# A hybrid RG-LRU and mLSTM decoder block: merge groups one gap on, masked scores first, branch sum on VectorE

## The chip, the cores and the metric

The kernel runs on the 8 cores of one Trainium2 chip. Each core takes two of the sixteen sequences and all weights; the cores do not talk to each other. The metric is the device time of the slowest core in microseconds.

## What is computed

The block normalises x, projects it with one wide matrix, runs two token mixers side by side and merges them (reference, cut):

```python
xn = rms_norm(x, g_pre)
proj = einsum("bsd,de->bse", xn, w_in)   # r_x r_z m_x m_z m_o m_i m_f gate_r gate_m
u = causal_dwconv(r_x, ...)              # RG-LRU: gates from u, then a scan over time
h_r = rg_lru(u, headwise(u, rg_w_a) + rg_b_a, headwise(u, rg_w_x) + rg_b_x, rg_lambda)
y_r = h_r * silu(r_z)
c = silu(causal_dwconv(m_x, ...))        # mLSTM: chunks of 128 tokens, 4 heads of 256
h_m = mlstm_chunkwise(q(c), k(c), v(m_x), i_pre, logf)
h_m = headnorm(sigmoid(m_o) * h_m) * ml_norm_g + ml_skip * c
y_m = h_m * silu(m_z)
y = sigmoid(gate_r) * (y_r @ w_branch_r) + sigmoid(gate_m) * (y_m @ w_branch_m)
out = x + rms_norm(y @ w_out, g_post)
```

x is 16 x 2048 x 1024, all in float32 outside; matmuls run in bf16.

## The kernel before

A core has 4096 tokens, cut into 8 tiles t of 512. Each tile has four pairs P = 4t + h, one for each mLSTM head and the two 128-channel blocks that go with it, so there are 32 pairs. A pair has four sub-chunks of 128 tokens. Every engine has its own hand-written program: one loop over P, in which calls stand in a fixed order, with places `gap(P, 0)` to `gap(P, 10)` between them. The merge of tile t-1 (32 groups of eight matmuls, in the order of `merge_order`: gr, br, gm, then gr, bm, br, gm for each j, and bm7 last) and its output projection (eight halves, "o") are laid into the gaps of tile t by the tables `GAPS_MERGE` (L32) and `GAPS_OUT` (L33). `item` on each engine does its part of a group:

- TensorE: eight matmuls of 512 columns (`merge_gate` L522, `merge_branch` L536, `out_half` L546).
- ScalarE: tanh of gr and gm (L855), square with row sum of an output half (L867).
- VectorE: (tanh + 1) x branch for br into t1m (L1191), for bm into y2 (L1193). A br product waits until the sum before it is done (`y_up`).
- GpSimd: the sum t1m + y2 into yT (L1452), and the scale of an output row (L1463).

The other steps that the change touches:

- `step_a` multiplies the score tile s by the causal mask into smT (TensorE L485, VectorE L1105); `step_b` reads smT (TensorE L511, then L515; VectorE L1129). `outer` (L500) and `state` (L1122, or L1117 for a first chunk) update the head's memory, `state_read` (ScalarE L843) hands it to TensorE.
- `rg_input` (L1064) is the RG-LRU's product of gate and input; `r_conv` (L1058) its convolution.
- The head path of pair P-1 runs in pair P: `heads_scale` (ScalarE L798) writes hn; from pair 8 to 30 SyncE transposes it by DMA (`heads_turn` L1629), in the others TensorE does (`heads_back` L454); `heads_out` on VectorE (L1166, L1169, L1181) makes ymT, which bm of the tile reads.
- In h=3 VectorE prepares the mLSTM gates of the next tile: `gate_scan` (L1012 to L1016), `gate_peaks` (L1021), `gate_shift` (L1026 to L1033), `gate_diagonal`; ScalarE's `gate_exp` waits for gate_shift.
- `out_scale` (L1212) and `out_sum` (L1221) finish output rows; `rows_out` stores them, `rows_in` loads rows of x (512 KB each).

SyncE issues nearly all DMAs in one queue in program order: `feed_h` (projection weights) and `feed_g` (merge and output weights) into rings of 8 slots of 256 KB, each load waiting until TensorE has left the slot. `gap` on SyncE feeds one merge weight for each group and four after output half (3, 0); at the start of a tile `feed_g(4)` loads four more. PSUM has eight banks: two belong to `outer`, the other six go round in the order of TensorE's fills, so a group waits until the fill six places before it has been emptied.

## Time and profile before

| | |
|---|---|
| time, median of 3 runs | 1517.99 us (1515.33 to 1521.65) |
| the profiled execution | 1517.85 us, span of its slowest core 1516.2 us |
| cores | 1490.5 to 1516.2 us, granted TensorE clock 0.987 to 0.993 |
| TensorE / VectorE / ScalarE / GpSimd busy | 1406.8 / 1013.7 / 993.5 / 433.1 us |
| DMA | 261.11 MB, mean 172 GB/s |

In the profile PE is TensorE, DVE VectorE, ACT ScalarE, POOL GpSimd, SP SyncE (SPq its queue of DMA issues); times are microseconds, "mean ns" nanoseconds; L12 is line 12 of the kernel. Idle time before an instruction is shown in brackets with what released it. PEclk is the granted clock as a share of full speed.

### The profile page before, as it was taken

The page shows a single profiled execution, that of the slowest core. Times are in us where ns is not written, and L with a number is a line of the kernel's source. Part 1 is how long each engine was busy: PE and PEld are TensorE (multiplying, and loading weights), DVE is VectorE, ACT ScalarE, POOL GpSimd, SP SyncE. Part 2 cuts the span into 40 slices and gives each one's busy share as a digit, 9 for nine tenths or more (in the row PEclk, how much of TensorE's full clock was granted, in tenths as well). Part 3 has the DMA queues.
Part 4 walks back from the last instruction along what each step waited for, and adds up shares of the span by engine and source line. Part 5 has one row for each costly group of instructions (what it writes and reads, how often), then busy time and mean ns, then how long its engine had stood idle before and what let it go on. Part 6 is the DMA issues. An engine that isn't in the chain of part 4 may idle for free.

```text
span 1516.2 us, 23780 instructions; the slowest of 8 cores (1490.5 to 1516.2 us)
## 1 busy us (share of the span) xinstructions
PE 1406.8 (93%) x7656; PEld 730.7 (48%) x7656; DVE 1013.7 (67%) x1851; ACT 993.5 (66%) x1663; POOL 433.1 (29%) x765
## 2 busy tenths in 40 slices
PE   4878899989999999999999999999999999999897
PEld 2444455544555454554455444554445545554443
DVE  2666766677665866768676785668767687666623
ACT  4877677675677766677676666767667776665512
POOL 4532334332222323212332222223232133222112
PEclk9999999999999999999999999999999999999999
DMA  9976599873976467563965538654676637555273
GB/s 181 224 170 137 94 259 230 186 194 117 259 182 166 138 185 200 157 183 97 252 174 142 183 112 236 180 163 137 170 214 166 181 111 216 140 134 165 90 235 127
DMA packets 190250, 261.11 MB, mean 172 GB/s; under 512 B 84016, under 2 KB 84528, under 8 KB 190128
## 3 DMA queue, kind: packets, MB, share of 16 engines
q1 hardware_dynamic: 177360, 236.44, 53.9%
q0 software_dynamic: 12768, 23.15, 10.7%
q8 instruction: 63, 1.03, 0.3%
q14 instruction: 59, 0.48, 0.1%
HBM read 227.36 MB, written 37.75 MB: 175 GB/s over the span
## 4 chain that ended last, share of the span: by engine, by line
PE 69%; DMA 9%; ACT 8%; DVE 6%; issue 4%; POOL 2%; SPq 1%; DVEq 0%; POOLq 0%; ACTq 0%
PE ps L354 24%; PE ps L522 13%; PE ps L536 13%; PE ps L546 5%; DMA s_hT<-s_hn 4%; PE ps L475 3%; DMA s_ringG<-wbf 3%; PE ps L413 3%; ACT s_hn L798 2%; PE ps L515 1%; DVE s_c L1166 1%; PE ps L500 1%; PE ps L434 1%; PE ps L423 1%; DMA s_xt<-x 1%
## 5 line engine op out<-in xcount | busy, mean ns | idle before, releaser
L354 PE MATMUL ps<-s_xnT,s_ringH 128*128 128x512 bf16 x2048 | 474.2, 380 | 4.4 <-DVE s_to_ L1129 3.4
L354 PEld LDWEIGHTS ps<-s_xnT,s_ringH 128*128 128x128 bf16 x2048 | 198.7, 98 | 227.7 <-DVE s_to_ L1129 6.5
L522 PE MATMUL ps<-s_xnT,s_ringG 128*128 128x512 bf16 x1024 | 240.2, 379 | 6.9 <-DMA s_ringG<-wbf 6.9
L1452 POOL TENSOR_TENSOR s_yT<-s_ty 128x512 bf16<-128x512 f32 x64 | 92.5, 1445 | 383.4 <-DVE s_ty L1193 383.3
L1058 DVE SCALAR_TENSOR_TENSOR s_u<-s_rxf,s_pv,s_u 128x512 f32<-128x512 f32 x192 | 160.3, 836 | 4.6
L855 ACT ACTIVATE s_trm<-ps 128x512 f32<-128x512 f32 x128 | 76.3, 596 | 124.9 <-PE ps L522 119.8
L522 PEld LDWEIGHTS ps<-s_xnT,s_ringG 128*128 128x128 bf16 x1024 | 99.8, 98 | 119.8 <-issue 10.7
L536 PE MATMUL ps<-s_ymT,s_ringG 128*128 128x512 bf16 x512 | 123.8, 382 | 11.7 <-DVE s_ymT L1181 8.5
L475 PE MATMUL ps<-s_ringH,s_xnT 128*128 128x256 bf16 x1024 | 127.9, 280 | 1.2 <-DMA s_ringH<-wbig 1.1
L782 ACT ACTIVATE s_szm<-ps 128x512 f32<-128x512 f32 x64 | 38.2, 597 | 133.6 <-PE ps L354 133.6
L546 PE MATMUL ps<-s_ringG,s_yT 128*128 128x512 bf16 x512 | 123.1, 389 | 1.0 <-POOL s_yT L1452 0.7
L536 PE MATMUL ps<-s_yrT,s_ringG 128*128 128x512 bf16 x512 | 122.1, 382 | 0.0
L475 PEld LDWEIGHTS ps<-s_ringH,s_xnT 128*128 128x128 bf16 x1024 | 101.8, 101 | 16.2 <-issue 1.6
L1418 POOL CAST s_ubf<-s_u 128x512 bf16<-128x512 f32 x64 | 39.3, 615 | 227.8 <-DVE s_u L1058 213.1
L1122 DVE SCALAR_TENSOR_TENSOR s_Cst<-s_Cst,s_gcol,ps 128x514 f32<-128x514 f32 x112 | 83.2, 743 | 20.1 <-PE ps L500 12.0
L843 ACT ACTIVATE s_Cbf<-s_Cst,s_gcol 128x514 bf16<-128x514 f32 x120 | 87.2, 727 | 5.4 <-DVE s_Cst L1122 3.9
L777 ACT ACTIVATE ps<-ps 128x512 f32<-128x512 f32 x64 | 37.3, 582 | 77.6 <-PE ps L354 77.3
L1193 DVE SCALAR_TENSOR_TENSOR s_ty<-s_trm,ps 128x512 f32<-128x512 f32 x64 | 44.0, 687 | 65.2 <-PE ps L536 64.9
L536 PEld LDWEIGHTS ps<-s_ymT,s_ringG 128*128 128x128 bf16 x512 | 50.2, 98 | 69.7 <-DVE s_ymT L1181 11.9
L1105 DVE TENSOR_TENSOR s_smT<-ps,s_maskT 128x128 bf16<-128x128 f32 x128 | 36.4, 284 | 66.4 <-PE ps L485 66.3
L546 PEld LDWEIGHTS ps<-s_ringG,s_yT 128*128 128x128 bf16 x512 | 50.1, 100 | 58.5 <-issue 6.4
L536 PEld LDWEIGHTS ps<-s_yrT,s_ringG 128*128 128x128 bf16 x512 | 50.2, 98 | 55.4 <-issue 1.3
(144 smaller groups left out, 2479.5 us busy)
## 6 DMA issues: line engine op xcount, KB each, us to landing
s_ringH<-wbf SPq DMA_DIRECT2D x280, 256.0 KB, 3.0
s_ringG<-wbf SPq DMA_DIRECT2D x280, 256.0 KB, 3.4
s_xt<-x SPq DMA_DIRECT2D x64, 512.0 KB, 5.3
out<-s_xt SPq DMA_DIRECT2D x32, 512.0 KB, 3.3
s_ringH<-wbig POOLq DMA_DIRECT2D x40, 256.0 KB, 7.7
wbf<-s_ringH SPq DMA_DIRECT2D x40, 256.0 KB, 6.6
s_ringG<-wbig POOLq DMA_DIRECT2D x40, 256.0 KB, 8.7
wbf<-s_ringG SPq DMA_DIRECT2D x40, 256.0 KB, 8.3
```

The lines of the kernel that those rows point to most:

```text
L354: i = E.do(e.matmul(bank(b), ringH[:, s, k, :], xnT[:, tb, k, :], start=k == 0, stop=k == KC - 1))
L413: i = E.do(e.matmul(bank(b), dgM[:, c, jj, :], mxb[:, e2, jj:jj + T], start=jj == 0, stop=jj == 3))
L475: i = E.do(e.matmul(bank(b)[:, s2 * 256:(s2 + 1) * 256].rearrange("p (a c) -> p a c", a=2), xnT[:, tb, k, t0:t0 + 128], ringH[:, s:s + 2, ...
L522: i = E.do(e.matmul(bank(b), ringG[:, s, k, :], xnT[:, it[1] % 3, k, :], start=k == 0, stop=k == KC - 1))
L536: i = E.do(e.matmul(bank(b), ringG[:, s, k, :], y[:, t % 2, k, :], start=k == 0, stop=k == KC - 1))
L546: i = E.do(e.matmul(bank(b).rearrange("p (a c) -> p a c", a=4), yT[:, k, sub * 128:(sub + 1) * 128], ringG[:, s - 3:s + 1, k, :], start=k ...
L843: E.do(e.activation(Cbf[:, sub % 2, :, 0:257], Cst[:, h, :, 0:257], AF.Copy, scale=gcol[:, t % 2, 32 + sub * 4 + h:33 + sub * 4 + h])).the ...
L855: E.do(e.activation(trm[:, g, :], bank(b), AF.Tanh, scale=0.5)).then_inc(emptied[b], 1)
L1058: E.do(e.scalar_tensor_tensor(u32[:, p2, :], rxf[:, p2, jj:jj + T], pv[:, PV_RCW + jj, c:c + 1], u32[:, p2, :], ALU.mult, ALU.add)).then_i ...
L1122: E.do(e.scalar_tensor_tensor(Cst[:, h, :, 0:257], Cst[:, h, :, 0:257], gcol[:, t % 2, 32 + sub * 4 + h:33 + sub * 4 + h], dc, ALU.mult, A ...
L1193: E.do(e.scalar_tensor_tensor(y2, trm[:, 1, :], 1.0, bank(b), ALU.add, ALU.mult)).then_inc(emptied[b], 1)
L1452: E.do(e.tensor_tensor(yT[:, j, :], t1m, y2, ALU.add)).then_inc(sem("y_up"), 1)
```

## The change

Each merge group is done one gap later: gr0 moves from gap 0 to gap 1 of h=0, and so on; bm7 moves from gap 10 of h=2 to gap 0 of h=3. The first output half moves from gap 2 to gap 3 of h=3, the second from 3 to 4; the other six stay. The sum of the branches is made by VectorE right behind the bm product. On ScalarE, heads_scale stands before gap 0 in h=0. On VectorE the mask of sub-chunk 0 comes before rg_input 0 (in tile 0 its state too); heads_out stands behind the mask of sub-chunk 1 in h=0 and in gap 5 in the other pairs; gate_shift (and in pairs 3 and 7 the scans) stand behind the first steps of sub-chunk 0; in the last pair the mask of sub-chunk 3 comes before out_scale. On SyncE heads_turn stands before gap 1 in h=0, the row load x(t+1, 1) behind gap 3 instead of gap 0, the row load x(t+2, 0) in front of the last weight loads of h=3 instead of behind them, and in the tail four merge weights are fed before the two row stores.

```diff
--- before.py
+++ after.py
@@ -29,8 +29,8 @@
 PV_RCW = 8
 PV_MCW = 12
 NPV = 16
-GAPS_MERGE = [(0, g) for g in range(11)] + [(1, g) for g in range(11)] + [(2, g) for g in range(11) if g != 4]
-GAPS_OUT = (2, 3, 5, 6, 7, 8, 9, 10)
+GAPS_MERGE = [(0, g) for g in range(1, 11)] + [(1, g) for g in range(11)] + [(2, g) for g in range(11) if g != 4] + [(3, 0)]
+GAPS_OUT = (3, 4, 5, 6, 7, 8, 9, 10)
 GAP_IF = 4


@@ -897,11 +897,13 @@
             queries(P)
             keys(P)
             state_read(P, 0)
+            if h == 0 and heads_by_dma(P - 1):
+                heads_scale(P - 1)
             gap(P, 0)
             rg_tanh(P, 0)
             gap(P, 1)
             rg_tanh(P, 1)
-            if heads_by_dma(P - 1):
+            if h != 0 and heads_by_dma(P - 1):
                 heads_scale(P - 1)
             if P == 0:
                 values(P)
@@ -1191,6 +1193,10 @@
                     E.do(e.scalar_tensor_tensor(t1m, trm[:, 0, :], 1.0, bank(b), ALU.add, ALU.mult)).then_inc(emptied[b], 1)
                 else:
                     E.do(e.scalar_tensor_tensor(y2, trm[:, 1, :], 1.0, bank(b), ALU.add, ALU.mult)).then_inc(emptied[b], 1)
+                    if t > 0:
+                        look(E, ("o", t - 1, 3, 1))
+                    after(E, it)
+                    E.do(e.tensor_tensor(yT[:, j, :], t1m, y2, ALU.add)).then_inc(sem("y_up"), 1)

         def gap(P, g):
             for it in GAP[(P, g)]:
@@ -1242,26 +1248,32 @@
                 x_turn(t + 1, 2 * h - 1)
             if P > 0 and not heads_by_dma(P - 1):
                 heads_out(P - 1)
-            if more and h == 3:
+            if more and h == 3 and heads_by_dma(P - 1):
                 gate_scan(t + 1)
                 gate_peaks(t + 1)
-                gate_shift(t + 1)
             gap(P, 1)
-            rg_input(P, 0)
             if P == 0:
+                rg_input(P, 0)
                 gate_columns(0)
             step_a(P, 0)
             if P < 4:
                 state(P, 0)
+            if P > 0:
+                rg_input(P, 0)
             rg_input(P, 1)
+            if more and h == 3 and not heads_by_dma(P - 1):
+                gate_scan(t + 1)
+                gate_peaks(t + 1)
             gap(P, 2)
             if P >= 4:
                 state(P, 0)
             step_b(P, 0)
-            if heads_by_dma(P - 1):
-                heads_out(P - 1)
+            if more and h == 3:
+                gate_shift(t + 1)
             gap(P, 3)
             step_a(P, 1)
+            if h == 0 and heads_by_dma(P - 1):
+                heads_out(P - 1)
             state(P, 1)
             gap(P, 4)
             if outs:
@@ -1270,6 +1282,8 @@
             if more and h == 3:
                 gate_diagonal(t + 1)
             gap(P, 5)
+            if h != 0 and heads_by_dma(P - 1):
+                heads_out(P - 1)
             if outs:
                 out_sum(t - 1, 0)
             gap(P, 6)
@@ -1289,13 +1303,15 @@
             gap(P, 8)
             if more and h < 2:
                 x_turn(t + 1, 2 * h)
+            if Q == NP:
+                step_a(P, 3)
             if outs:
                 out_scale(t - 1, 2)
             if t > 0:
                 rg_out(P, 1)
             if Q < NP:
                 mx_copy(Q, 0)
-            step_a(P, 3)
+                step_a(P, 3)
             state(P, 3)
             if Q < NP:
                 mx_copy(Q, 1)
@@ -1444,13 +1460,7 @@
             E.do(e.tensor_tensor(rs4[:], epsv[:], neghalf[:], ALU.pow)).then_inc(sem("rs4_up"), 1)

         def item(it):
-            if it[0] == "bm":
-                _b, t, j = it
-                after(E, it)
-                if t > 0:
-                    look(E, ("o", t - 1, 3, 1))
-                E.do(e.tensor_tensor(yT[:, j, :], t1m, y2, ALU.add)).then_inc(sem("y_up"), 1)
-            elif it[0] == "o" and it[3] == 1:
+            if it[0] == "o" and it[3] == 1:
                 _o, t, sub, _h = it
                 i = 4 * t + sub
                 s = sub % 2
@@ -1548,8 +1558,6 @@
                 u_cast(Q, 1)
             feed_h()
             gap(P, 10)
-        for j in range(8):
-            item(("bm", NT - 1, j))
         for sub in range(NSUB):
             item(("o", NT - 1, sub, 1))

@@ -1654,14 +1662,14 @@
             if h == 0 and t > 1:
                 feed_g(4)
             gap(P, 0)
+            if h == 0 and heads_by_dma(P - 1):
+                heads_turn(P - 1)
             if P == 0:
                 rows_in(("x", 1, 0))
-            if h == 0:
-                rows_in(("x", t + 1, 1))
             if P == 0:
                 e.dma_start(out=gpost_bc[:], in_=gpost_d.partition_broadcast(128)).then_inc(sem("gpost_in"), 16)
             gap(P, 1)
-            if heads_by_dma(P - 1):
+            if h != 0 and heads_by_dma(P - 1):
                 heads_turn(P - 1)
             if t > 1 and h == 0:
                 rows_out(t - 2, 2)
@@ -1669,6 +1677,8 @@
             if t > 1 and h == 0:
                 rows_out(t - 2, 3)
             gap(P, 3)
+            if h == 0:
+                rows_in(("x", t + 1, 1))
             feed_h(2)
             gap(P, 4)
             if h == 2 and t > 0:
@@ -1692,6 +1702,8 @@
                 rows_in(("r", t - 1, 2))
             if prev:
                 rows_out(t - 1, 1)
+            if h == 3:
+                rows_in(("x", t + 2, 0))
             feed_h()
             if Q < NP:
                 feed_h(2)
@@ -1699,8 +1711,6 @@
             gap(P, 9)
             if h == 2 and t > 0:
                 rows_in(("r", t - 1, 3))
-            if h == 3:
-                rows_in(("x", t + 2, 0))
             if h == 0:
                 rows_in(("x", t + 1, 2))
             feed_h()
@@ -1709,9 +1719,10 @@
                 rows_turn(t + 1, 2 * h + 1)
             if h == 0:
                 rows_in(("x", t + 1, 3))
+        feed_g(4)
         rows_out(NT - 2, 2)
         rows_out(NT - 2, 3)
-        feed_g(16)
+        feed_g(12)
         for sub in range(NSUB):
             rows_in(("r", NT - 1, sub))
         feed_g(28)
```

## Rows read from the trace of the kernel before

**Rows 1.** The page, busy time: engine, us, share of the span, instructions.

```profile
PE 1406.8 (93%) x7656; PEld 730.7 (48%) x7656; DVE 1013.7 (67%) x1851; ACT 993.5 (66%) x1663; POOL 433.1 (29%) x765
```

**Rows 2.** TensorE's waits: line, releaser, us in total, times, longest.

```profile
PE ps L511 <- DVE s_smT L1105: 34.2, 23, 4.4
...
PE ps L536 <- DVE s_ymT L1181: 8.5, 8, 2.4
...
PE ps L522 <- DMA s_ringG<-wbf: 6.9, 5, 1.9
```

**Rows 3.** Windows: us; PE, PEld, DVE, ACT, POOL busy; PEclk; DMA; GB/s.

```profile
551.95:599.18 47.23, 43.57 (x235) 22.39 (x234) 31.20 (x57) 31.81 (x52) 15.93 (x25) 1.00 0.81 235
...
599.18:642.25 43.07, 43.07 (x236) 22.53 (x234) 29.90 (x53) 31.41 (x51) 10.97 (x17) 1.00 0.66 164
...
686.05:729.46 43.41, 40.36 (x222) 21.05 (x221) 36.33 (x67) 29.87 (x56) 10.64 (x23) 1.00 0.38 102
...
1394.08:1433.52 39.44, 33.20 (x172) 16.94 (x171) 24.18 (x48) 24.62 (x47) 6.45 (x13) 0.91 0.21 64
...
927.40:932.60 5.20, 5.20 (x18) 2.03 (x17) 2.40 (x6) 0.73 (x1) 1.53 (x3) 0.67 0.79 274
```

**Rows 4.** Groups of instructions by line: busy us, mean ns, idle before.

```profile
L1452 POOL TENSOR_TENSOR s_yT<-s_ty 128x512 bf16<-128x512 f32 x64 | 92.5, 1445 | 383.4 <-DVE s_ty L1193 383.3
...
L1181 DVE TENSOR_TENSOR s_ymT<-s_c,s_szm 128x512 bf16<-128x512 f32 x64 | 42.7, 708 | 0.0
```

**Rows 5.** In order of time, start us, us: P12, P12, P16, P20.

```profile
561.25 2.07 ACT L798 ACTIVATE s_hn<-s_to_,s_nmr,s_rs 128x256 bf16<-128x256 f32 x4
...
568.93 1.42 DVE L1166 SCALAR_TENSOR_TENSOR s_c<-s_hT,s_pv,s_c 128x512 f32<-128x512 bf16 x2 [2.97 <-DMA s_hT<-s_hn]
...
748.05 0.39 PE L536 MATMUL ps<-s_ymT,s_ringG 128*128 128x512 bf16 x1 [2.35 <-DVE s_ymT L1181]
...
926.17 0.39 PE L536 MATMUL ps<-s_ymT,s_ringG 128*128 128x512 bf16 x1 [2.34 <-DVE s_ymT L1181]
```

**Rows 6.** In order of time: gr0 in P12 and P28, then its weights.

```profile
555.73 1.89 PE L522 MATMUL ps<-s_xnT,s_ringG 128*128 128x512 bf16 x8 [1.88 <-DMA s_ringG<-wbf]
...
1266.05 1.89 PE L522 MATMUL ps<-s_xnT,s_ringG 128*128 128x512 bf16 x8
...
548.46 1.85 SPq L1591 DMA_DIRECT2D s_ringG<-wbf  x4
...
1260.11 2.05 SPq L1591 DMA_DIRECT2D s_ringG<-wbf  x4
```

**Rows 7.** In order of time, P15: TensorE at step_b, then VectorE.

```profile
694.54 0.28 PE L511 MATMUL ps<-s_wva,s_smT 128*128 128x257 bf16 x1 [1.28 <-DVE s_smT L1105]
...
700.23 0.28 PE L511 MATMUL ps<-s_wva,s_smT 128*128 128x257 bf16 x1 [1.30 <-DVE s_smT L1105]
...
686.33 0.69 DVE L1193 SCALAR_TENSOR_TENSOR s_ty<-s_trm,ps 128x512 f32<-128x512 f32 x1 [0.86 <-PE ps L536]
...
687.08 2.37 DVE L1012 TENSOR_TENSOR_SCAN s_gB<-s_gl,s_Bc 4x512 f32<-4x512 f32 x1
...
694.22 0.27 DVE L1105 TENSOR_TENSOR s_smT<-ps,s_maskT 128x128 bf16<-128x128 f32 x1
```

**Rows 8.** In order of time: TensorE in P30, P7, P31, tail; then SyncE.

```profile
1366.73 0.28 PE L511 MATMUL ps<-s_wva,s_smT 128*128 128x257 bf16 x1 [2.13 <-DVE s_smT L1105]
...
339.76 0.28 PE L511 MATMUL ps<-s_wva,s_smT 128*128 128x257 bf16 x1 [4.25 <-DVE s_smT L1105]
...
1408.22 0.28 PE L511 MATMUL ps<-s_wva,s_smT 128*128 128x257 bf16 x1 [2.79 <-DVE s_smT L1105]
...
1426.43 0.39 PE L511 MATMUL ps<-s_wva,s_smT 128*128 128x257 bf16 x1 [2.84 <-DVE s_smT L1105]
...
1443.75 3.33 PE L536 MATMUL ps<-s_ymT,s_ringG 128*128 128x512 bf16 x8 [2.60 <-DMA s_ringG<-wbf]
...
1438.65 20.87 SPq L1591 DMA_DIRECT2D s_ringG<-wbf  x16
```

## Prediction

> **What bounds the kernel now.** I read the busy shares first, then TensorE's waits, then the span cut at each pair's first value matmul, then the lists in order of time. TensorE is busy for 93% of the span and VectorE for 67% [rows 1], so only time in which TensorE stands still, or runs at half clock, can be won. Its waits [rows 2] have few causes: the masked score tile (L1105, 34.2 us in 23 waits), the last chunks of ymT (8.5 us, nearly all in the first pair of a tile), and gate weights still on their way (6.9 us). I call the four pairs of a tile h=0 to h=3. A pair with eleven merge groups and no wait, P13, takes 43.07 us; P12, with the same groups, 47.23; P15, with eight output halves and no merge group, 43.41; the last pair, P31, 39.44 [rows 3]. So h=0 gives away about 4 us and h=3, whose matmuls alone are some 40 us, about 3. The second loss is the clock. After a stop of 2.34 us in P20 [rows 5] the next 5.2 us had a granted clock of 0.67 [rows 3], part of it at the lower of the two levels (1.2 of 2.4 GHz): 0.33 of 5.2 us, 1.7 us, is what a half-clock stretch costs. A stop of 2.35 us in P16 [rows 5] fell in a pair no longer than P12, without such a stretch, so stops of some 2.4 us bring it sometimes.
>
> **The branch sum on VectorE.** It removes 64 GpSimd additions of 1445 ns and adds 64 VectorE ones. Nearest row: L1181, two f32 inputs and a bf16 output of the same shape, 708 ns [rows 4]. That is 45 us more VectorE work, 1014 to 1059, or 70% of the span. In mid-tile the next pair's matmuls hide it: VectorE is busy for 29.9 of P13's 43.1 us [rows 3]. The price is only paid where TensorE waits for VectorE right behind a bm group, which is the start of h=3 (below). At the very end the sum of j=7 is on the path, and 0.7 us replace 1.4.
>
> **h=0: the head path first.** In P12 ScalarE starts the four normalisations at 561.25, S+9.3 from the pair's start S=551.95, and VectorE waits 2.97 us for the transpose, until S+17.0 [rows 5]. bm0's last chunks therefore wait. After the change heads_scale stands ahead of the gate tanhs. Values, queries and the state read end at S+4.0 (the row at 561.25 less the tanhs, by the same durations), so hn is ready at S+6.1. SyncE still has keys_turn and four weight loads ahead (until about S+6.7), so the transpose lands at about S+12.5. bm0 moves past one step_b only (0.33 us), because every group moved by a gap. VectorE now masks s1 first, then does heads_out (2.7 us): done by S+16, needed at S+18. The ymT waits go: eight in four pairs, 8.5 us [rows 2], the longest being those of P16 and P20, and P20's half clock, 1.7. That is 10.2 us. The cost is that ra0's tanh now ends at S+6.5, and with six rotating banks the out gates' bank is the one ra0 leaves. TensorE asks for it at S+5.8 in P12, at S+4.9 in P16 and S+4.5 where no weight is late. I take 1.0 us in four pairs, 4.0 together, and 2.0 in P28. Bounds: 0 to 2 us each.
>
> **Late weights.** gr0 waits in the first pair of five tiles, 6.9 us together [rows 2], P12's being 1.88 [rows 6]. Its group starts 0.4 us later in order (behind one pair of gate matmuls), which takes that much off: 2.1 us. The row load of tile t+2 goes from behind these four weight loads to in front of them. P28 is the row that bears on it: no such load exists there, the weights were issued just as far ahead of the pair (1260.11, S-4.2; P12 548.46, S-3.5), and gr0 did not wait [rows 6]. So a 512 KB load issued behind does slow them. In front it is mostly done when they start, but delays their issue by 0.6 us. I take zero, with bounds of +1.2 us and -2.2 us each (512 KB at the 235 GB/s of P12 [rows 3]).
> The Trainium skill, DMA: Bandwidth & Descriptors (Queues, rings and completion order), says that each DMA engine consumes one queue's descriptors in ring order. By that rule alone the load behind would be harmless and the load in front would cost its whole time; P28 against P12 speaks against the first half.
>
> **h=3: what is put in front of the mask.** Before, VectorE did the scans and gate_shift ahead of rg_input and the mask, and step_b0 started at 694.54, S+8.5, step_b1 after another 1.30 us wait [rows 7]. After, gap 0 holds bm7: TensorE runs it until S+3.5, VectorE does its product and sum until S+5.2, and only then come the two scans and the product between (3.4 to 4.2 us by 687.08 and its followers), then the mask: step_b0 at S+8.9. TensorE is there at S+6.4 and stands for 2.5 us. The output half that covered part of this has moved behind. In return step_b1 has 1.7 us more cover and does not wait. gate_shift now delays gate_exp and the output squares on ScalarE; then heads_out (2.7 us) stands ahead of out_sum 0 and of out_scale 1, which frees the bank of o20: I find 1.2 us of wait there. Stalls are 3.0 before and 3.7 after, less a queries wait of 0.5 which bm7 covers. A stop of 2.5 us can bring half clock (1.7 us), part of which the bank wait absorbs. I take -0.5 us in each of five tiles, -2.5. Bounds: +1.2 (no bank wait) to -3 each.
>
> **The other pairs.** h=2: six of L1105's 23 waits [rows 2], at step_b1, the longest 2.13 us in P30 [rows 8], 4.7 us together, because heads_out stood before it; in gap 5 it is behind: +4.7. P7: 4.25 us [rows 8] and half clock become 1.5 plus a wait of 3.7 for the state copy behind the scans: +0.2. P3: the mask leaves the scans behind it, but step_b1 then waits for them: +1.8. Together +2.0.
>
> **P31 and the tail.** P31 has no scans. Its two waits of 2.79 and 2.84 us [rows 8] and the half clock behind them (twice 1.7) come to 9 us. bm7 covers the first; step_a3 ahead of out_scale shortens the second to 0.5; a new wait of 2.7 us at step_b2 (heads_out and out_sum 0 ahead of its mask) and perhaps half clock remain: +4.9. In the tail bm0 waits 2.60 us, its load issued at 1438.65 behind a row store that waits for out_sum [rows 8], and the group runs in 3.33 us for 1.89. With feed_g(4) in front both go, +4.0; the head path is then due within 0.3 us of it. The last sum gives +0.6.
>
> **Sum** against the profiled execution (1517.85 us, span 1516.2; the median is 1517.99, so the same scale): 10.2 - 4.0 - 2.0 + 2.1 - 2.5 + 4.7 + 2.0 + 4.9 + 4.0 + 0.6 = 20.0. 1517.9 less 20 gives 1498; I say 1497.
>
> **Rivals.**
> 1. h=3 costs more: each stop brings a half-clock stretch that nothing absorbs, and the bank wait stays: 3 us in five tiles. 1512. For it: the tail's bm0, after a stop of 2.60 us, took 3.33 us for eight matmuls where P28's gr0 took 1.89 [rows 6, 8]. Against it: P16's 2.35 us had no such stretch.
> 2. The row load in front holds the weights back by its whole time, 2.2 us in five tiles: 1508. For it: the DMA engines are busy for 0.81 of P12 [rows 3]. Against it: P28. The skill's ring-order rule (same page) would give this time.
> 3. Better: no bank wait in h=0 or h=3, and weights in time: 4.0 + 2.0 + 6 + 3 us. 1483.
> 4. Slower than before: the scans behind bm7. It is one chain on VectorE in h=3: bm7, sum, scans, mask, shift, output scales, heads_out, out_sum, and out_sum 1 releases the store and with it the next tile's weights. If the chain ends 4 us later than I count, step_b0, o20 and gr0 each wait for it, with half clock: 6 us in five tiles, 1528. It decides once h=3 and h=0 together lose over 4 us a tile more than I count.
> 5. It does not do what it says: the waits move, and nothing is won. 1518.
>
> **How the numbers follow.** Forecast (1489 to 1505) 0.55, rival 1 0.13, rival 2 0.12, rival 3 0.10, rival 4 0.07, rival 5 0.03. A measurement of this kernel tells about 0.5% (7.6 us) from no change. Faster: forecast, 2 and 3, 0.77; same: 1 and 5, 0.16; slower 0.07. The range goes from rival 3 to rival 1: 1482 to 1513.
>
> **What would show it.** Right: no ymT wait in h=0, none for the mask in h=2, one stop of some 2.5 us at step_b0 in h=3 with the VectorE row before it a scan, a short wait in h=0 for ra0's tanh, the bm0 wait in the tail gone, VectorE at about 1059 us. Wrong: gr0 waits over 3 us; granted clock below 0.9 in every h=3; waits of TensorE for the branch sum; or P12 not shorter than 45.5 us, which is its 47.23 less the group that left.

## The result and the profile after

The changed kernel takes 1502.61 us, the median of four executions, beside 1517.76 for the kernel before on the same chip. The ratio is 0.9896, with a 95% interval of 0.9874 to 0.9918: about 1% faster, 15 us, where 20 were forecast. The profiled execution took 1502.65 us, and its slowest core 1501.1. (The ratios, and the times given for the experiments, leave out executions in which the cores of one die or of both ran at a lower clock; one of the four here was such, and the median of the other three is 1502.56 us.)

The page, its head and the busy times, and under it the waits of TensorE on the slowest core (7): instruction, what it waited for, us in total, times, longest.

```profile
span 1501.1 us, 23757 instructions; the slowest of 8 cores (1488.4 to 1501.1 us)
PE 1408.0 (94%) x7656; PEld 732.7 (49%) x7656; DVE 1037.8 (69%) x1915; ACT 995.3 (66%) x1663; POOL 347.5 (23%) x701
```

```profile
PE ps L511 <- DVE s_smT L1107: 20.6, 10, 4.9
PE ps L522 <- DMA s_ringG<-wbf: 8.7, 6, 2.7
PE ps L475 <- ACT s_tr L755: 3.7, 3, 2.0
```

Against [rows 2]: the mask cost 34.2 us in 23 waits and now costs 20.6 in 10; the waits for ymT (8.5 us) are gone; those for gr0's weights have grown from 6.9 us; and there is a new one, for the bank that ra0's gate tanh (L755) empties. The same three groups on core 5, a faster one:

```profile
PE ps L511 <- DVE s_smT L1107: 21.1, 10, 4.9
PE ps L475 <- ACT s_tr L755: 7.7, 5, 2.0
PE ps L522 <- DMA s_ringG<-wbf: 1.7, 1, 1.7
```

The two cores run the same program. Where one waits for weights the other waits for the bank, and the sums are 12.4 and 9.4 us. That is the first lead: two waits that stand for each other.

The span cut at the pairs' first value matmuls (length, busy times of the five engines, granted clock, DMA share, GB/s), for P12, P13, P15, P16, P20, P28, P31 and the tail:

```profile
549.42:595.08 45.66, 43.00 (x228) 22.05 (x227) 32.05 (x58) 31.75 (x52) 12.07 (x21) 0.96 0.92 236
595.08:638.17 43.09, 43.09 (x236) 22.56 (x235) 30.26 (x57) 31.67 (x51) 8.72 (x19) 1.00 0.65 165
681.44:727.18 45.74, 43.49 (x230) 22.38 (x228) 35.21 (x68) 30.60 (x57) 9.53 (x22) 0.96 0.34 100
727.18:772.40 45.22, 43.28 (x228) 22.08 (x227) 32.53 (x59) 31.13 (x51) 11.83 (x21) 0.96 0.84 236
904.80:948.56 43.76, 41.89 (x230) 21.90 (x228) 32.79 (x59) 31.52 (x52) 11.60 (x21) 1.00 0.81 237
1256.58:1301.80 45.22, 43.19 (x228) 22.41 (x227) 30.91 (x57) 27.72 (x46) 9.83 (x17) 0.96 0.70 192
1386.22:1422.71 36.49, 33.06 (x180) 17.34 (x179) 25.03 (x50) 25.93 (x50) 6.42 (x14) 0.95 0.28 74
1422.71:1501.10 78.39, 70.00 (x328) 31.55 (x328) 32.45 (x43) 17.02 (x36) 8.77 (x14) 0.97 0.59 194
```

P12 went from 47.23 us to 45.66 [rows 3], but it lost a merge group, which is 1.73 us of matmuls (from the start of one group to the start of the next); net it did not gain on this core. P28 took 43.07 us before (1264.31 to 1307.38) and takes 45.22 with a group less. P15 went from 43.41 to 45.74 with a group more, P31 from 39.44 to 36.49 with a group more.

Two places where this time goes, in order of time (start us, us). First h=0: gr0 and, in P28, the out gate that wants ra0's bank.

```profile
554.41 3.38 PE L522 MATMUL ps<-s_xnT,s_ringG 128*128 128x512 bf16 x8 [2.66 <-DMA s_ringG<-wbf]
...
1263.20 2.85 PE L475 MATMUL ps<-s_ringH,s_xnT 128*128 128x256 bf16 x16 [2.03 <-ACT s_tr L755]
1265.84 2.68 PE L536 MATMUL ps<-s_yrT,s_ringG 128*128 128x512 bf16 x8
```

A group of eight takes 1.89 us at the full clock [rows 6]; behind these two stops groups take 3.38 and 2.68, so both brought half clock with them (0.96 is the granted clock of P12 and of P28). Second the start of h=3 in P15, TensorE and then VectorE:

```profile
690.32 0.28 PE L511 MATMUL ps<-s_wva,s_smT 128*128 128x257 bf16 x1 [2.25 <-DVE s_smT L1107]
690.44 0.49 PE L515 MATMUL ps<-s_Cbf,s_qT 128*128 128x257 bf16 x2
690.94 3.38 PE L546 MATMUL ps<-s_ringG,s_yT 128*128 128x512 bf16 x8
...
685.18 0.69 DVE L1195 SCALAR_TENSOR_TENSOR s_ty<-s_trm,ps 128x512 f32<-128x512 f32 x1 [3.94 <-PE ps L536]
685.91 0.69 DVE L1199 TENSOR_TENSOR s_yT<-s_ty 128x512 bf16<-128x512 f32 x1
...
686.66 1.27 DVE L1014 TENSOR_TENSOR_SCAN s_gB<-s_gl,s_Bc 4x512 f32<-4x512 f32 x1
...
690.01 0.25 DVE L1107 TENSOR_TENSOR s_smT<-ps,s_maskT 128x128 bf16<-128x128 f32 x1
```

VectorE is idle for 3.94 us, then does bm7's product and sum, the scans, and only then the mask, at S+8.6. TensorE stands for 2.25 us and runs the next group at half clock.

### The profile page after: what moved, and what is told of

Same layout as the page of the kernel before. It is cut to its first block, busy times and chain, and to the rows that moved or that the text cites. A ratio compares the mean times of both kernels' runs of the same rounds, so it can differ in the third digit from the quotient of the medians.

```text
span 1501.1 us, 23757 instructions; the slowest of 8 cores (1488.4 to 1501.1 us)
## 1 busy us (share of the span) xinstructions
PE 1408.0 (94%) x7656; PEld 732.7 (49%) x7656; DVE 1037.8 (69%) x1915; ACT 995.3 (66%) x1663; POOL 347.5 (23%) x701
## 4 chain that ended last, share of the span: by engine, by line
PE 78%; DMA 6%; ACT 5%; DVE 4%; issue 3%; POOL 2%; SPq 1%; POOLq 0%; DVEq 0%; ACTq 0%
PE ps L354 25%; PE ps L522 15%; PE ps L536 15%; PE ps L475 6%; PE ps L546 6%; PE ps L413 3%; DMA s_ringG<-wbf 2%; PE ps L515 2%; PE ps L500 2%; DMA s_ringH<-wbig 1%; PE ps L423 1%; PE ps L434 1%; DMA s_xt<-x 1%; ACT s_hn L798 1%; PE ps L511 1%
## 5 line engine op out<-in xcount | busy, mean ns | idle before, releaser
L522 PE MATMUL ps<-s_xnT,s_ringG 128*128 128x512 bf16 x1024 | 244.0, 383 | 8.8 <-DMA s_ringG<-wbf 8.7
L522 PEld LDWEIGHTS ps<-s_xnT,s_ringG 128*128 128x128 bf16 x1024 | 100.1, 98 | 123.2 <-issue 13.1
L1060 DVE SCALAR_TENSOR_TENSOR s_u<-s_rxf,s_pv,s_u 128x512 f32<-128x512 f32 x192 | 157.0, 818 | 4.6
L546 PE MATMUL ps<-s_ringG,s_yT 128*128 128x512 bf16 x512 | 124.6, 392 | 1.6 <-DMA s_ringG<-wbf 0.8
L475 PEld LDWEIGHTS ps<-s_ringH,s_xnT 128*128 128x128 bf16 x1024 | 100.4, 100 | 21.3 <-ACT s_tr L755 4.5
L1195 DVE SCALAR_TENSOR_TENSOR s_ty<-s_trm,ps 128x512 f32<-128x512 f32 x64 | 44.0, 687 | 84.7 <-PE ps L536 84.3
L1131 DVE SCALAR_TENSOR_TENSOR s_to_<-s_to_,ps 128x257 f32<-128x257 f32 x128 | 53.5, 418 | 38.0 <-PE ps L515 36.7
L546 PEld LDWEIGHTS ps<-s_ringG,s_yT 128*128 128x128 bf16 x512 | 50.2, 100 | 60.1 <-issue 8.8
L1387 POOL TENSOR_SCALAR s_ms<-s_ss 128x1 f32<-128x1 f32 x32 | 11.3, 354 | 289.8 <-ACT s_xs L706 289.5
```

Source lines behind the costliest of these rows:

```text
L475: i = E.do(e.matmul(bank(b)[:, s2 * 256:(s2 + 1) * 256].rearrange("p (a c) -> p a c", a=2), xnT[:, tb, k, t0:t0 + 128], ringH[:, s:s + 2, ...
L522: i = E.do(e.matmul(bank(b), ringG[:, s, k, :], xnT[:, it[1] % 3, k, :], start=k == 0, stop=k == KC - 1))
L546: i = E.do(e.matmul(bank(b).rearrange("p (a c) -> p a c", a=4), yT[:, k, sub * 128:(sub + 1) * 128], ringG[:, s - 3:s + 1, k, :], start=k ...
L1060: E.do(e.scalar_tensor_tensor(u32[:, p2, :], rxf[:, p2, jj:jj + T], pv[:, PV_RCW + jj, c:c + 1], u32[:, p2, :], ALU.mult, ALU.add)).then_i ...
L1131: E.do(e.scalar_tensor_tensor(to_[:, sub, 0:257], to_[:, sub, 0:257], 1.0, bank(b)[:, 128:385], ALU.add, ALU.mult)).then_inc(emptied[b], 1)
L1195: E.do(e.scalar_tensor_tensor(y2, trm[:, 1, :], 1.0, bank(b), ALU.add, ALU.mult)).then_inc(emptied[b], 1)
```

## The eight cores side by side

The time is that of the slowest core, and which core that is changes from execution to execution. So I cut every core's span at its pair starts and took the mean of the eight, for the kernel before, the changed one and each experiment (us; "h=0" is P8 to P28, six pairs, "h=3" P11 to P27, five pairs; gr0 and bank are the waits of L522 for weights and of the out gate for ra0's tanh). Each row is one execution. The runs were made on several chips, each beside the kernel before on the same chip; so the ratios compare the times, and the stretches show where the time goes.

| kernel | ratio to before | h=0 | h=2 | h=3 | P31 to end | mean span | gr0 | bank |
|---|---|---|---|---|---|---|---|---|
| before | 1 | 275.3 | 264.0 | 217.3 | 118.4 | 1507.6 | 4.5 | 0 |
| changed | 0.9896 | 265.4 | 258.4 | 225.3 | 113.9 | 1493.0 | 5.0 | 5.6 |
| x_early | 0.9898 | 263.8 | 258.4 | 224.2 | 114.1 | 1490.4 | 3.2 | 6.8 |
| x_behind | 0.9909 | 265.8 | 258.4 | 225.1 | 114.4 | 1494.4 | 2.3 | 8.2 |
| heads_mid | 0.9879 | 257.4 | 258.4 | 225.3 | 113.9 | 1487.5 | 3.5 | 0 |
| heads_x | 0.9844 | 255.6 | 258.4 | 225.6 | 114.2 | 1486.1 | 1.8 | 0 |
| heads_undo | 0.9878 | 260.3 | 258.4 | 224.4 | 113.9 | 1488.4 | 3.6 | 0 |
| scans_first | 0.9955 | 265.7 | 258.4 | 230.1 | 113.9 | 1500.4 | 6.0 | 5.5 |
| scans_square | 0.9937 | 266.1 | 258.4 | 228.5 | 113.8 | 1497.9 | 6.7 | 4.1 |
| all_four | 0.9840 | 255.2 | 258.4 | 226.8 | 114.2 | 1485.9 | 1.5 | 0 |
| five_moves | 0.9756 | 255.4 | 258.4 | 211.1 | 114.9 | 1472.7 | 0.9 | 0 |
| sum_gpsimd | 0.9911 | 265.5 | 258.4 | 225.2 | 114.0 | 1494.4 | 3.6 | 6.5 |
| sum_alone | 1.0020 | 274.5 | 267.1 | 217.2 | 117.5 | 1509.5 | 3.2 | 0 |
| tail_old | 0.9903 | 266.3 | 258.4 | 224.8 | 115.7 | 1496.5 | 5.1 | 5.5 |

h=1 takes 259.1 to 259.4 us in all of them. The half widths of the ratios' intervals go from 0.0014 (five_moves) to 0.0038 (all_four), most are 0.002 to 0.003. Moving a merge group alone takes 1.73 us out of each h=0 pair and puts it into each h=3 pair and P31. With that taken off, the change gave, on the mean core: h=0 -0.5 us (275.3 - 265.4 - 6 x 1.73), h=2 +5.7, h=3 +0.6, P31 to the end +6.2, P0 to P7 +2.7, h=1 -0.1; together 14.6, the difference of the mean spans.

Two of these need care. The stretch P0 to P7 took 370.7 to 373.3 us in the five kernels whose code is the same up to there (changed, heads_mid, heads_undo, scans_first, tail_old; 373.4 in the kernel before), because P1 to P3 vary (P3 alone 37.5 to 38.8 us). What repeats in all five is a gain of 1.0 us in each of P4 and P5 and a loss of 0.15 in each of P6 and P7, 1.7 us together. And h=0 is a sum of unlike parts: P8 lost 1.4 us, P12 to P24 together gained 3.6, P28 lost 2.7.

## Experiments

**The row load.** x_early puts it ahead of the second row store, x_behind back behind the gate weights:

```diff
+            if h == 3:
+                rows_in(("x", t + 2, 0))
             if prev:
                 rows_out(t - 1, 1)
-            if h == 3:
-                rows_in(("x", t + 2, 0))
```

> The changed kernel with one step of SyncE moved: the row load of tile t+2 (512 KB) in h=3 is issued before the second row store instead of behind it. In P11 SyncE stands for 9 us at that store, waiting for VectorE's output sum, while the DMA engines are idle for the last 6 of them, so the load would be over before the gate weights are issued. Theory: the weights of gr0 are late because this load shares the DMA engines with them. Then the five gr0 waits of the changed kernel (0.95, 2.66, 1.94, 0.76, 1.30 us) shrink to under 1 us together, P12 and P16 lose their half-clock stretches as well (1.7 us each), and the time falls by 7 to 10 us, to 1493 to 1496. Rival: the eight weight loads of 256 KB each that are issued from S-2.9 on are late by themselves (SyncE's issue and the engines' rate), and the load in front of them takes nothing: waits within 1 us of those before, time within 2 us of 1502.6.

> The changed kernel with this same row load put back where the kernel before had it, behind the four gate weight loads (one gap later). The prediction took the move as worth nothing, between -1.2 and +2.2 us a tile. By the theory that what stands in front delays and what stands behind does not (ring order), gr0's waits fall from 7.6 us to about 2 and the time to about 1496. By the theory that a load behind slows the earlier weights as much, the waits stay near 7 us and the time within 2 us of 1502.6. If the load in front had been a gain, the time would rise to 1506 or more.

The intervals of both cover the changed kernel's ratio, 0.9896: 0.9898 [0.9878, 0.9917] and 0.9909 [0.9885, 0.9933]. The waits did move. gr0's fell from 5.0 us on the mean core to 3.2 and 2.3; the bank's rose from 5.6 to 6.8 and 8.2. The sums are 10.5, 10.0 and 10.5. On x_behind's slowest core:

```profile
PE ps L475 <- ACT s_tr L755: 8.4, 5, 2.0
...
PE ps L522 <- DMA s_ringG<-wbf: 1.7, 2, 0.9
```

So the theory (gr0's wait costs time) was wrong as put: if gr0 comes earlier, the out gate asks for ra0's bank earlier and waits for what was saved. The weights waited longer with the load in front (5.0) than behind (2.3), by 2.7 us in five tiles and not by the 11 that its whole time would be (2.2 us each, the prediction's bound). The Trainium skill, DMA: Bandwidth & Descriptors (Queues, rings and completion order), says that each DMA engine consumes one queue's descriptors in ring order. By that rule a load in front delays the weights and one behind does not; the sign here agrees with it. The size is rough: the other runs with the load at the changed kernel's place and the same code in h=3 waited 3.5 to 5.1 us, and the eight cores of x_behind 0 to 6.3.

**The normalisations behind the first gate tanh.** In h=0 on ScalarE:

```diff
-            if h == 0 and heads_by_dma(P - 1):
-                heads_scale(P - 1)
             gap(P, 0)
             rg_tanh(P, 0)
+            if h == 0 and heads_by_dma(P - 1):
+                heads_scale(P - 1)
             gap(P, 1)
```

> The changed kernel with ScalarE's four normalisations in h=0 one step later: behind the first gate tanh (which empties ra0's bank), ahead of the second. Theory: TensorE's waits for that bank (1.11 us in P20, 0.57 in P24, 2.03 in P28, with half clock behind it in P28) go, some 4 us and one or two half-clock stretches, and the head path, some 0.7 us later, is still in time for ymT: 1495 to 1498. Rival 1: the bank wait only passes to the next bank, since the second tanh is then behind the normalisations: time within 2 us of 1502.6. Rival 2: the transpose lands too late by that step and the ymT waits come back (1 us or more in h=0): 1503 to 1508.

> The changed kernel with both small moves of h=0 together: the row load before the second row store, and the four normalisations behind the first gate tanh. Averaged over the eight cores, the changed kernel waits 5.0 us for gr0's weights and 5.6 us for ra0's bank; the load moved alone leaves 3.2 and 6.8, put behind 2.3 and 8.2, the normalisations moved alone 3.5 and 0. Theory: the two waits stand for each other, since a late gr0 covers the tanh; so only both together empty h=0. Weights about 2 us, bank 0, the pairs P12, P16 and P28 at 42.0 us (their floor in the run with the normalisations moved), mean span 1485 to 1487 and time 1493 to 1496. Rival: the load's place is worth nothing once the bank is free in time, and this run repeats the one with the normalisations alone: weights 3.5 us, mean span 1487.5, time about 1499.

heads_mid: 1495.1 us, ratio 0.9879 [0.9855, 0.9904]. No wait for the bank is left on any core, none for ymT came back, and h=0 got 8.0 us shorter, more than the 5.6 of waits: gr0's waits were 1.5 us shorter too, and the half clock that had followed the bank wait in six cases (P20 on three cores, P28 on three, 1.7 us each, 1.3 on the mean core) went with it. By the ratios the time followed by only 2.6 us, and the intervals overlap: P0 to P7 took 2.6 us more in this execution, and on its slowest core gr0 still waited 6.9 us, where the mean core waited 3.5. heads_x is that with the load early: gr0 1.8 us, 0.9844 [0.9817, 0.9872]. Its mean span is as expected (1486.1). In h=0 the two together give 9.8 us and apart 1.6 and 8.0. "Only both together" was wrong: the bank's move does most of it. Of the 1.6 us, 1.1 lie in P8, which never waits for that bank; in P12 to P28, where both waits occur, the load's move gives 0.5 us by itself and 1.5 once the bank's wait is gone.

**The head path as before.** Only h=0's head path was put back on ScalarE, SyncE and VectorE; the merge groups stay one gap on:

```diff
-            if h == 0 and heads_by_dma(P - 1):
-                heads_scale(P - 1)
             gap(P, 0)
             rg_tanh(P, 0)
             gap(P, 1)
             rg_tanh(P, 1)
-            if h != 0 and heads_by_dma(P - 1):
+            if heads_by_dma(P - 1):
                 heads_scale(P - 1)
...
+            if h == 0 and heads_by_dma(P - 1):
+                heads_out(P - 1)
             gap(P, 3)
             step_a(P, 1)
-            if h == 0 and heads_by_dma(P - 1):
-                heads_out(P - 1)
...
             gap(P, 0)
-            if h == 0 and heads_by_dma(P - 1):
-                heads_turn(P - 1)
...
             gap(P, 1)
-            if h != 0 and heads_by_dma(P - 1):
+            if heads_by_dma(P - 1):
                 heads_turn(P - 1)
```

> The changed kernel with the head path of h=0 alone as before: normalisations behind both gate tanhs, the transpose issued one gap later, heads_out ahead of the second mask. Theory (the step of the prediction that gave 10.2 us less 6.0 for ra0's bank): the waits for ymT return, the waits for ra0's bank (5.6 us on the mean of the cores) go, and since bm0 now stands one gap further on than in the kernel before, only a part of the ymT waits returns: 3 to 8 us of them, time 1500 to 1508. Rival 1: the gap by which the merge groups moved is by itself enough cover, no ymT wait over 1 us: then moving the head path only cost, and the time falls to 1496 or less, as with the normalisations in the middle. Rival 2: all of it returns with half clock: 1510 or more.

1496.7 us, ratio 0.9878 [0.9861, 0.9894]. The time is at rival 1's bound, and its mechanism is what the trace shows: not one wait for ymT on any core, no wait for the bank, and h=0 5.0 us shorter than with the head path moved. P12 of core 5, which starts at S=553.23, ScalarE, VectorE and TensorE:

```profile
560.82 2.07 ACT L798 ACTIVATE s_hn<-s_to_,s_nmr,s_rs 128x256 bf16<-128x256 f32 x4
...
566.24 1.42 DVE L1166 SCALAR_TENSOR_TENSOR s_c<-s_hT,s_pv,s_c 128x512 f32<-128x512 bf16 x2 [0.53 <-DMA s_hT<-s_hn]
567.57 1.29 DVE L1181 TENSOR_TENSOR s_ymT<-s_c,s_szm 128x512 bf16<-128x512 f32 x2
...
569.46 1.89 PE L536 MATMUL ps<-s_ymT,s_ringG 128*128 128x512 bf16 x8
571.19 1.89 PE L536 MATMUL ps<-s_yrT,s_ringG 128*128 128x512 bf16 x8
```

hn starts at S+7.6 where it was S+9.3 [rows 5], in the same place of ScalarE's order. Before, the second pair of gate matmuls stood on TensorE behind gr0 and br0; now only gr0 is ahead of it, one group or 1.73 us less. And VectorE's wait for the transpose is 0.53 us for 2.97 [rows 5]. SyncE issued it at 562.96 here, 3.3 us before it landed. In the kernel before it took 5.4 us (563.38 to about 568.8), and a 512 KB row load had been issued 4.1 us ahead of it, which the change has put behind gap 3 and this run keeps there. SyncE in P12 of the kernel before:

```profile
559.29 0.44 SPq L1605 DMA_DIRECT2D s_xt<-x  x1
...
563.38 1.22 SPq L1629 DMA_TRANSPOSE s_hT<-s_hn  x1
```

P28 of the kernel before is the control that lay in its own trace. It has the head path and the groups in their old places, but there are no rows left to load, neither at this place nor behind gr0's weights:

```profile
1273.71 1.23 SPq L1629 DMA_TRANSPOSE s_hT<-s_hn  x1
...
1277.01 1.42 DVE L1166 SCALAR_TENSOR_TENSOR s_c<-s_hT,s_pv,s_c 128x512 f32<-128x512 bf16 x2 [0.73 <-DMA s_hT<-s_hn]
```

Its transpose lands after 3.1 to 3.3 us on all eight cores, and none of them waits for ymT. In P12 to P24 of that kernel it takes 3.6 to 6.9 us, 5.3 on the mean of 32 cases, and in heads_undo 3.0 to 4.6, mean 3.4. So of the 3.1 us by which hT lands earlier after the pair's start in heads_undo (S+12.5 for S+15.6 on the mean), 1.9 are the shorter transpose and 1.2 its earlier issue, and bm0 comes 1.0 us later on top. In the changed kernel, whose transpose is issued at S+6.0 beside the gate weights, it takes 5.4 again and lands at S+11.4: of 3.1 us by which the moved head path issues it earlier, 1.1 are left when it lands. That a row load in front lengthens the transpose is what P28 suggests; gr0's weights are late in P12 to P24 as well, and no run moved the load alone.

In P12 of heads_undo ymT is complete at 568.86, S+15.6, and bm0 starts at S+16.2. What it costs is a mask behind heads_out: L511 waits 23.9 us on the mean core instead of 21.0. heads_mid, with the head path moved but one step later, has the same ratio (0.9879 and 0.9878), so it is the place ahead of the first gate tanh that cost.

**h=3: the scans, the square and the output scales.** Three moves, each built on the one before. scans_first puts the scans ahead of gap 0 on VectorE; scans_square also puts the first output square on ScalarE ahead of the gate's squares; five_moves has these two, both of heads_x, and the output scales of the second row block ahead of heads_out. all_four is five_moves without the last.

```diff
+            if more and h == 3 and heads_by_dma(P - 1):
+                gate_scan(t + 1)
+                gate_peaks(t + 1)
             gap(P, 0)
...
+            if h == 3:
+                gap(P, 3)
             rg_square(P, 0)
             rg_square(P, 1)
...
             gap(P, 5)
+            if outs:
+                out_scale(t - 1, 1)
             if h != 0 and heads_by_dma(P - 1):
                 heads_out(P - 1)
...
             rg_product(P, 1)
-            if outs:
-                out_scale(t - 1, 1)
```

> The changed kernel with VectorE's two gate scans of h=3 ahead of bm7's product and sum instead of behind them. In P15 VectorE is idle for 3.94 us before that product, so the scans (1.3 us and their followers) would be free there. Theory: the stop of 2.2 us at the first step_b of h=3 shrinks to under 0.5 us in five tiles and the half-clock stretch behind it goes (1.7 us): 8 to 18 us, 1485 to 1495. Rival: the scans delay bm7's product by as much as they take, TensorE then waits for bm7's bank or for the queries instead, and the mask comes no earlier: time within 2 us of 1502.6. Second rival: the scans are not ready that early (they wait for ScalarE's logarithm), and everything behind them on VectorE is late: 1505 or more.

> The changed kernel with the two scans ahead of bm7's product on VectorE (as in the run that came out slower) and, new, ScalarE's square of the first output half in h=3 ahead of the gate's squares and exponentials. With the scans alone the mask came 3.2 us earlier but that square ended at S+15.3 as before, and TensorE waited 2.4 us for its bank instead, at the fourth half. Theory: ScalarE's order is the next bound of h=3, and with the square 2.5 us earlier neither stop is left: h=3 1.5 to 2.5 us shorter in five tiles, mean span 1481 to 1487, time 1490 to 1495. Rival: the bank wait passes on to the next half or to the queue of squares and output scales, and h=3 keeps its length: time 1500 to 1507.

> All four moves on top of the changed kernel: load before the store, normalisations behind the first tanh, scans ahead of bm7's product, square ahead of the gate's squares. Theory: they act in different pairs and add: 5 to 7 us in h=0 (two waits gone) and 8 to 12 us in h=3, mean span 1475 to 1481, time 1482 to 1489. Rival: what h=3 gains returns as a gr0 wait, because the weights cannot be issued before the last output halves have been read: mean span 1484 or more, time 1491 or more.

> The kernel with all four moves, and one more on VectorE: the output scales of the second row block (they empty the banks of its two halves) ahead of heads_out and of the first output sum, in h=3. With the scans and the square moved, h=3 did not get shorter: TensorE now waits 2.5 us once a tile for the bank of the fifth output half, because these scales stand in VectorE's queue behind heads_out (2.7 us), the sum (1.27) and two products (1.27), and half clock follows (3.37 us for eight matmuls that otherwise take 1.89). Theory: this is the wait that the prediction put at 1.2 us, and it is the last one: h=3 falls from 45.4 us on the mean of five pairs to 42 to 43.5, mean span 1472 to 1479, time 1480 to 1486. Rival: the scales are ready early but the squares of ScalarE, or the mask of the third block, then end last, and h=3 stays above 44.5: mean span above 1482, time above 1489.

scans_first was slower than the changed kernel: 1506.2 us, 0.9955 [0.9933, 0.9976]. The mask came early (S+5.4) and the stop at step_b0 went, but another took its place, on the slowest core:

```profile
PE ps L546 <- DVE s_ty L1218: 11.1, 5, 2.5
PE ps L511 <- DVE s_smT L1107: 10.2, 5, 4.9
```

I read it as a wait for ScalarE's square, at the fourth output half. That was wrong: with the square 2.5 us earlier (scans_square, 0.9937 [0.9913, 0.9962]) L546's waits for these scales stayed at 11.0 to 11.1 us on every core. P15 of all_four on core 5 shows where it stands, TensorE and then VectorE:

```profile
699.81 3.37 PE L546 MATMUL ps<-s_ringG,s_yT 128*128 128x512 bf16 x8 [2.48 <-DVE s_ty L1221]
...
693.96 1.40 DVE L1171 SCALAR_TENSOR_TENSOR s_c<-s_hT,s_pv,s_c 128x512 f32<-128x512 bf16 x2
695.28 1.27 DVE L1186 TENSOR_TENSOR s_ymT<-s_c,s_szm 128x512 bf16<-128x512 f32 x2
696.48 1.27 DVE L1230 SCALAR_TENSOR_TENSOR s_xt<-s_trm,s_rs,s_xt 128x1024 f32<-128x1024 f32 x1
697.68 0.27 DVE L1110 TENSOR_TENSOR s_smT<-ps,s_maskT 128x128 bf16<-128x128 f32 x1
697.88 1.27 DVE L1074 TENSOR_TENSOR s_a2s<-s_a2s,s_u 128x512 f32<-128x512 f32 x2
699.08 1.27 DVE L1221 TENSOR_TENSOR s_ty<-ps,s_gpost_bc 128x512 f32<-128x512 f32 x2
```

It is the fifth half (o20), whose bank the scales at 699.08 empty; ahead of them stand heads_out, the sum of the first block, a mask and two products, 5.1 us. The prediction had named this wait and put it at 1.2 us; the changed kernel does not show it, because TensorE, held up 2.2 us at step_b0, comes late enough: in P15 of core 5 the fifth half starts at S+23.9 in the changed kernel and in scans_first alike, and the mask's stop hid the bank's. With the scales moved (five_moves) it starts at S+21.3, and the wait is gone: 1478.09 us, ratio 0.9756 [0.9743, 0.9770]. By the ratios that is 21 us less than the changed kernel (24.5 by the two times, which are of different chips). Its P12, P15, P20 and P28 on its slowest core:

```profile
548.94:591.09 42.15, 41.29 (x224) 21.70 (x227) 31.92 (x58) 31.42 (x52) 11.51 (x21) 1.00 0.90 249
677.45:719.23 41.78, 41.39 (x226) 22.14 (x228) 35.50 (x66) 30.32 (x57) 10.27 (x22) 1.00 0.45 122
889.70:931.95 42.25, 41.68 (x225) 21.87 (x228) 32.64 (x59) 31.41 (x52) 11.09 (x21) 1.00 0.88 243
1233.83:1275.85 42.02, 41.54 (x223) 21.67 (x226) 30.83 (x57) 27.38 (x46) 10.30 (x17) 1.00 0.72 207
```

The granted clock is 1.00 in all four. h=3 is 14.2 us shorter than in the changed kernel, and each of its five pairs takes the same time on all eight cores to 0.05 us. No run moved the output scales alone, so how much of this needs the scans and the square in front stays open. all_four alone, 0.9840 [0.9803, 0.9878], is heads_x again: there the scans and the square had bought nothing yet. The expectation for it was wrong; the rival's times came true (mean span 1485.9), but not its reason, since gr0's waits did not grow (1.5 us).

**The branch sum by itself.** Taken back to GpSimd in the changed kernel, and moved alone in the kernel before (the added lines):

```diff
+                    if t > 0:
+                        look(E, ("o", t - 1, 3, 1))
+                    after(E, it)
+                    E.do(e.tensor_tensor(yT[:, j, :], t1m, y2, ALU.add)).then_inc(sem("y_up"), 1)
```

> The changed kernel with only the branch sum back on GpSimd (64 additions of 1.45 us). Theory: in mid-tile nothing waits for it, so it is worth its 0.6 us at the very end and, behind bm7, about nothing: without the sum in front VectorE's scans start 0.7 us earlier, but the first runs beside GpSimd's addition (2.37 us in the kernel before, 1.27 us after the change). Time within 2 us of 1502.6, mean span 1493 to 1495, VectorE's busy time back by less than 44 us because its other instructions lengthen. Rival: the sum on VectorE is itself a large part of the gain (y is complete earlier and GpSimd no longer slows VectorE): 1507 or more. Second rival: it costs, because the mask in h=3 stands behind it: 1499 or less.

> The kernel before with only the branch sum moved to VectorE. Theory: as when it was taken back in the changed kernel (time the same within 1 us), it is worth the 0.6 us at the end and no more: within 2 us of 1517.8, and in h=3 the mask no later, since there bm7 is not yet in front of it. The waits for ymT in h=0 stay. Rival: GpSimd freed of 64 additions shortens VectorE's scans (2.37 to 1.27 us in P15), which stand ahead of the mask in h=3, and the longer VectorE queue costs nothing: 1 us in seven tiles, 1510 to 1512. Second rival: 45 us more on VectorE push heads_out and the masks back: 1521 or more.

1502.67 us, ratio 0.9911 [0.9889, 0.9933], and 1519.1 us, 1.0020 [0.9996, 1.0044]: no difference that can be measured either way, as expected. Alone it shortens the end (117.5 for 118.4) and lengthens h=2 by 3.1 us, where heads_out still stood ahead of the mask.

**The tail.** Only the order of SyncE behind the last pair as before (`feed_g(16)` behind the two row stores).

> The changed kernel with only the tail's order on SyncE as before: the four gate weight loads behind the two last row stores. The prediction put their move at 4.0 us (2.6 us of wait at bm0 and 1.4 us of half clock, read on one core). Theory: the wait comes back on every core, and the stretch from P31's start to the end, 113.9 us on the mean of the eight cores, grows to 116.5 to 118; time 1504 to 1508. Rival: on most cores another wait of the tail (for ymT, or for the weights behind these) covers it, the stretch grows by under 1 us and the time stays within 2 us of 1502.6; then the gain in the tail came from the merge group's place and not from this move.

1502.0 us, ratio 0.9903 [0.9869, 0.9937], which covers the changed kernel's 0.9896: the move can't be seen in the time. The stretch from P31 to the end is 1.8 us longer on the mean core, between the two expectations, and 5 us on the worst (119.8 for 114.9, core 7 in both).

## Why the prediction was right, and where it was not

The direction held, and 15 us came of 20: 1502.6 lies in the likeliest case's range (1489 to 1505). The mechanism held in part: TensorE's waits were the bound, those of h=2 and of ymT went, and the stop at step_b0 came as drawn. But the step that carried half of the forecast failed, and one of the prediction's own signs of being wrong came up, P12 at 45.66 us on the traced core for a bound of 45.5 (the mean core's P12 gained 1.2 us net). That the sum still landed in the range is partly luck: h=0 came out 6.8 us worse than forecast and the end 3.3, h=3, h=2 and the first tiles 3.1, 1.0 and 0.7 better. By its steps, forecast and then what the mean core gave:

- **h=0, +6.3 forecast (10.2 - 4.0 - 2.0 + 2.1), -0.5 measured. This is the step that failed.** It credited the end of the ymT waits to the head path's move, since "bm0 moves past one step_b only (0.33 us)". heads_undo shows that the rest of the change does it without that move. Two things were missing from the count: the second gate matmuls, on which the head path hangs, move a whole group ahead (the transpose is issued 1.2 us earlier on the mean), and the transpose itself takes 1.9 us less once the row loads have moved, which the prediction put at nothing though its own P28 row showed a pair with no load and no wait. With the head path left in place, h=0 gains 4.6 us (275.3 - 260.3 - 10.4); moving it took 5.0 away. Its price was sized rightly: 4.0 us in P12 to P24 and 2.0 in P28 were forecast, 3.7 and 1.9 of waits found, and 1.3 of half clock behind them. P8, which the sum leaves out, lost 1.4 us: where no weight is late it takes 44.8 us in both kernels, though it has a group fewer.
- **Late weights, +2.1 forecast, -0.5.** gr0's later place in the order did not shorten the wait (4.5 before, 5.0 after). And it was priced as a separate term, while the runs show that it and the bank wait cover each other.
- The ymT loss was read on the slowest core with its half clock, 10.2 us. The mean core waited 7.2 us, the fastest (1490.5 us span) 2.2, of which 1.4 in P31. The slowest core lost more than the mean by gr0 too (6.9 us for 4.5), and a sum made from its rows forecasts a core that the next execution need not have.
- **h=3, -2.5 forecast, +0.6 measured** (-2.3 on the traced core 7). The stop came where it was expected, at 2.2 us for 2.5 and with a scan ahead of the mask; the bank wait of 1.2 us showed as 0.3 at most, as the stop hid it. Half clock followed in 15 of 40 cases (five pairs on eight cores), at 1.2 to 1.7 us each: P11 takes 44.54 us on core 1 and 45.97 on core 7. Core 7 had it four times, and is the slowest.
- **h=2, +4.7 forecast, +5.7 measured; P0 to P7, +2.0 forecast, +2.7 measured.** h=2 came as said: its mask waits, 4.3 to 4.7 us on every core, are gone. P0 to P7 is right in sum only by luck: the forecast put it into P3 (+1.8) and P7 (+0.2), which stayed as they were, and what repeats is in P4 and P5 (1.0 us each), less 0.3 in P6 and P7.
- **P31, tail and last sum, +9.5 forecast, +6.2 measured.** P31 itself was right (4.7 on the traced core). The tail's load move was worth 1.8 us on the mean core, not 4.0: again a row of the slowest core, whose bm0 waited 2.60 us where core 0 waited 1.3 and core 7 not at all for weights.
- **VectorE, 1059 us forecast, 1037.8.** The 64 sums cost 44.3 us as said; other instructions gave 20 back: 12 when GpSimd's additions go (below), the other 8 already between the kernel before and sum_gpsimd, which no run explains.

Of the rivals, the stop's half clock (1) is real but hit 15 cases of 40. The load in front (2) costs gr0's weights 2.7 us, roughly, and the time nothing that can be measured. Rival 3, no bank wait and weights in time, did not come, but five_moves is close to that case, with gr0's waits at 0.9 us, and lies below its 1483. The scans behind bm7 (4) did not delay the chain in the changed kernel by the 4 us it asked for, but the same queue behind heads_out decided scans_first.

## What to carry to other kernels

When a step is moved in one engine's order, recompute when its inputs come from the new order of the producing engine before adding a second move for the same wait: here the wait was gone without it, and the second move, as placed, only cost. Before a wait is priced as a gain, look for the wait that is due next behind it: gr0's and the bank's, the mask's and the output bank's hid each other, and in h=3 only the run that took both away gained anything. Before a wait is put down to what stands in front of it, look for a pair in the same trace that lacks it, as P28 did here. With several cores, make the sum from all of them: the slowest core's rows overstate what a repeatable edit can win.

## What was not expected of the hardware

VectorE's instructions lengthen while GpSimd adds f32 tiles. Groups of VectorE by line (busy us, mean ns; then idle time before), in the changed kernel and then in sum_gpsimd:

```profile
L1060 DVE SCALAR_TENSOR_TENSOR s_u<-s_rxf,s_pv,s_u 128x512 f32<-128x512 f32 x192 | 157.0, 818 | 4.6
L1018 DVE TENSOR_TENSOR s_gA<-s_gA,s_gB 4x512 f32<-4x512 f32 x8 | 5.4, 670 | 0.0
```

```profile
L1060 DVE SCALAR_TENSOR_TENSOR s_u<-s_rxf,s_pv,s_u 128x512 f32<-128x512 f32 x192 | 160.3, 835 | 4.6
L1018 DVE TENSOR_TENSOR s_gA<-s_gA,s_gB 4x512 f32<-4x512 f32 x8 | 8.7, 1089 | 0.0
```

The product between the scans (L1018) takes 1089 ns on the mean with GpSimd's additions and 670 without. The mean is a mix: four of its eight instances in sum_gpsimd run beside an addition and take 1.50 to 1.51 us, the other four 0.67. VectorE's busy time is 1005.6 us with the sum on GpSimd and 1037.8 with it on VectorE, so 44.3 us of work added 32. Not all of VectorE's work lengthens: the first scan (L1014), beside an addition in five of eight instances, took 2.38 us in one and 1.26 in the other four. Both lines shown have two inputs in SBUF; bm's product (L1195), one of whose inputs is in PSUM, takes 687 ns in either kernel. The Trainium skill, SBUF — State Buffer (Who interferes with whom), says that a VectorE instruction with two SBUF inputs contends with a GpSimd instruction that reads SBUF, and that one with at most one such input, outside the two-port modes, does not: by that rule, the trace agrees.

Identical stops had unlike prices. The stop at step_b0 of h=3 is 2.2 us on nearly every core (2.16 to 2.25, once 1.92); in 25 of 40 cases it cost about that (44.54 us for P11 where five_moves takes 42.43), in the other 15 half clock followed and it cost 1.2 to 1.7 us more. With no stop left, each pair of h=3 takes the same time on all eight cores to 0.05 us, where the cores had differed by 1.7 us (P27, 44.56 to 46.27). Part of what looks like noise between cores and runs was this.
